# A hybrid decoder step on eight cores: x by column groups, early output-weight chunks, one load queue in the first block, queries' tiles in three chunks

## The edit

- x is laid out as group, part, tile, column instead of tile, column. A load of an x tile lands in three pieces per partition. The weight ring lies now over x's first two groups and part of the third.
- Parameters, x and the first block's quarters are all issued by SyncE, in one order; the small constants are issued by GpSimd after the fourth x tile. ScalarE issues none of them.
- The first ten quarters' remainders are made by VectorE, the later ones by GpSimd as before.
- The first block's two u tiles advance together, one x tile at a time. Setup arithmetic of VectorE is moved: some ahead of x, some behind the row sums.
- Chunks 0 to 2 of the output weights are loaded when the last u tile is done, under the last gate tiles. GpSimd rounds all three and makes two of their remainders; y's two remainders are made by VectorE.
- The queries' x tiles are split in chunks 4 to 6 of keys and values (4, 6, 6 tiles) instead of 4 to 8 (4, 3, 3, 3, 3).

```diff
-XQ_TILES = [range(0), range(0), range(0), range(0, 4), *[range(n, n + 3) for n in range(4, KT, 3)]]
+XQ_TILES = [range(0), range(0), range(0), range(0, 4), range(4, 10), range(10, KT), range(0), range(0)]
-W_AT_X = {0: 0, 1: 1, 3: 2, 5: 3, 7: 4, 9: 5, 11: 6, 13: 7}
+W_AT_X = {0: 1, 2: 2, 3: 3, 6: 4, 7: 5, 10: 6, 11: 7, 14: 8, 15: 9}
+LOW_DVE = 10
+EARLY = 3
+PART = KT * P // 4
...
-    xh = sb("xh", [P, KT, NT], F32R, z)
...
+    xs = sb("xs", [P, GROUPS, 2, KT, TG], F32R, z)
+    z.close()
+
+    wraw = sb("wraw", [P, RING, KT, P])
+    wsp = sb("wsp", [P, RING, 2, KT, P], F32R)
...
# SyncE
+        sp.dma_start(prm[:], t["prm"]).then_inc(S["par_in"], 16)
+        n = 0
         for k in range(KT):
-            sp.dma_start(xland[:, k, :], t["x_t"][:, k, :]).then_inc(X_IN[k], 16)
-            if k % 2 and k >= KT // 2 - 1:
+            sp.dma_start(xland[:, :, 1, k, :], by_group(t["x_t"][:, k, :])).then_inc(X_IN[k], 16)
+            if k in (0, 1, 3, 6, 8, 10, 12, 14):
                 load_quarter(n)
                 n += 1
         for n in range(n, BLOCKS * BQ):
             load_quarter(n)
+        sp.wait_ge(S["w_used"], used(BLOCKS - 1, 1))
+        for c in range(EARLY):
+            load_chunk(c)
         sp.wait_ge(S["w_used"], BLOCKS * 4 * NQ)
...
# GpSimd
+        pool.wait_ge(S["w_split"], LOW_DVE)
+        for n in range(LOW_DVE, BLOCKS * BQ):
             hi, lo = quarter_parts(n)
             pool.wait_ge(S["w_hi"], n + 1)
             pool.tensor_tensor(lo, raw[:, n % RAWQ, :], hi.bitcast(F32), ALU.subtract).then_inc(S["w_split"], 1)
...
+        def low(c):
+
+            pool.wait_ge(S["c_hi"], c + 1)
+            raw_c, hi, lo = flat(wraw[:, c % RING]), flat(wsp[:, c % RING, 0]).bitcast(F32), flat(wsp[:, c % RING, 1])
+            for n in range(0, KT * P, PART):
+                op = pool.tensor_tensor(lo[:, n:n + PART], raw_c[:, n:n + PART], hi[:, n:n + PART], ALU.subtract)
+            op.then_inc(S["c_lo"], 1)
...
+        high(0)
+        high(1)
+        pool.wait_ge(S["conv_lo"], 3 * (BLOCKS - 1) + 2)
+        low(0)
+        y_high(0)
+        low(1)
+        y_high(1)
+        high(2)
...
# TensorE
+        def first_products():
+
+            for j in range(NQ):
+                pe.wait_ge(S["w_split"], AT[0, 1, j] + 1)
+                for k in range(j * QK, j * QK + QK):
+                    pe.wait_ge(S["x_lo"], k + 1)
+                    for tile in range(2):
+                        for n, (wp, xp) in enumerate(PASSES):
+                            for g in range(GROUPS):
+                                op = pe.matmul(ps[:, 3 * tile + g, 0:TG], qsp[:, RANK[0, tile, j] % NQ, wp, k % QK, :],
+                                               xs[:, g, xp, k, :], start=(k == 0 and n == 0), stop=(k == KT - 1 and n == 2))
...
# VectorE
         for k in range(KT):
             x_tile(k)
+            if k in W_AT_X:
+                low_quarters(W_AT_X[k])
...
                     if s == 2:
                         last_inputs(0)
-                    if s == 3:
+                    if s == 4:
                         y_low(0)
-                    if s == 4:
-                        low(0)
                         last_inputs(1)
             if i == BLOCKS - 1:
                 last_inputs(2)
+                y_low(1)
                 return
...
         def last_recur():
 
-            low(1)
             own.wait()
```

More of the change, by code:

```diff
@@ L145, in program @@
     z = ExitStack()
-    xh = sb("xh", [P, KT, NT], F32R, z)
[L147 to L150, removed]
-    z.close()
+    xland = sb("xland", [P, GROUPS, 2, KT, TG], where=z)
+    z.close()
+    z = ExitStack()
+    xs = sb("xs", [P, GROUPS, 2, KT, TG], F32R, z)
+    z.close()
+    wraw = sb("wraw", [P, RING, KT, P])
+    wsp = sb("wsp", [P, RING, 2, KT, P], F32R)
     z = ExitStack()
@@ L161, in program @@
     biasb = sb("biasb", [P, 2, 2 * NB, 2 * OWN])
-    wsp = sb("wsp", [P, RING, 2, KT, P], F32R)
-    wraw = sb("wraw", [P, RING, KT, P])
     z = ExitStack()
@@ L183, in program, with by_group @@
     xsum = cv[:, 0, :]
+    def by_group(ap):
+        return ap.rearrange("p (g n) -> p g n", g=GROUPS)
     xsq = [cv[:, k, :] if k < 2 else (h, rc)[k // 2 % 2][:, k % 2, :] for k in range(KT)]
@@ L231, in program @@
              "bias_sb bias_out blk_out root_in root_done dve_step act_step u_read g_read gs_ready gt_ready cv_ready conv_hi "
-             "conv_lo ri_done r_read i_read i_turned w_ready root oc_ready state_out y_ready y_out0 y_out1 y_in0 y_in1 stage_hi stage_lo stage_lo_pool "
+             "conv_lo ri_done r_read i_read i_turned w_ready root oc_ready state_out y_ready y_out0 y_out1 y_in0 y_in1 stage_hi stage_lo "
              "wraw0 wraw1 wraw2 wraw3 c_hi c_lo c_used c_read o_sq o_acc norm_mm acc_ready xres_in x1_ready x1_hi x1_sq x1_lo xq_hi xq_lo x1_sum "
@@ L307, in load_quarter @@
         def load_quarter(n):
-            sp.wait_ge(S["w_split"], n - RAWQ + 1)
+            if n >= RAWQ:
+                sp.wait_ge(S["w_split"], n - RAWQ + 1)
             sp.dma_start(raw[:, n % RAWQ, :], quarter(n)).then_inc(RAW[n % RAWQ], 16)
@@ L314, in load_chunk @@
             sp.dma_start(wraw[:, c % RING], t["w_b"][c]).then_inc(WRAW[c % RING], 16)
-        n = RAWQ
+        sp.dma_start(prm[:], t["prm"]).then_inc(S["par_in"], 16)
+        n = 0
         for k in range(KT):
-            sp.dma_start(xland[:, k, :], t["x_t"][:, k, :]).then_inc(X_IN[k], 16)
-            if k % 2 and k >= KT // 2 - 1:
+            sp.dma_start(xland[:, :, 1, k, :], by_group(t["x_t"][:, k, :])).then_inc(X_IN[k], 16)
+            if k in (0, 1, 3, 6, 8, 10, 12, 14):
                 load_quarter(n)
@@ L328, in _ @@
             sp.dma_start(yland[:, tiles, :], y_t[:, tiles, :]).then_inc(S[f"y_in{n}"], 16)
-            load_chunk(n)
-        for c in range(len(Y_PARTS), CHUNKS):
+        for c in range(EARLY, CHUNKS):
             load_chunk(c)
@@ L343, in _ @@
         pool.memset(eps[:], EPS).then_inc(S["eps_ready"], 1)
+        pool.wait_ge(X_IN[3], 16)
+        pool.dma_start(ohx, t["onehot"]).then_inc(S["tab_in"], 16)
+        pool.dma_start(tab[0:NBUCKET, :], t["table"]).then_inc(S["tab_in"], 16)
+        pool.dma_start(ident[:], t["ident"]).then_inc(S["const_in"], 16)
+        for dst, src in ((keep, "keep"), (halo, "halo"), (nsk, "sinks"), (nsks, "sinks_s")):
+            pool.dma_start(dst[:], t[src]).then_inc(S["mask_in"], 16)
         def flat(ap):
@@ L352, in high @@
             pool.tensor_scalar(flat(wsp[:, c % RING, 0]), flat(wraw[:, c % RING]), 1.0, 1.0, ALU.mult, ALU.mult).then_inc(S["c_hi"], 1)
-        for n in range(BLOCKS * BQ):
+        pool.wait_ge(S["w_split"], LOW_DVE)
+        for n in range(LOW_DVE, BLOCKS * BQ):
             hi, lo = quarter_parts(n)
@@ L357, in _, with y_high @@
             pool.tensor_tensor(lo, raw[:, n % RAWQ, :], hi.bitcast(F32), ALU.subtract).then_inc(S["w_split"], 1)
-        pool.wait_ge(S["w_used"], BLOCKS * 4 * NQ)
-        for n, tiles in enumerate(Y_PARTS):
-            pool.wait_ge(S[f"y_in{n}"], 16)
[L361 to L366, removed]
+        def low(c):
[4 more added lines that the diff above has]
+            op.then_inc(S["c_lo"], 1)
+        def y_high(n):
+            pool.wait_ge(S[f"y_in{n}"], 16)
+            pool.tensor_scalar(flat(yh[:, Y_PARTS[n], :]), flat(yland[:, Y_PARTS[n], :]), 1.0, 1.0, ALU.mult, ALU.mult).then_inc(S["stage_hi"], 1)
+        high(0)
[6 more added lines that the diff above has]
+        high(2)
         pool.wait_ge(S["y_ready"], 2 * BLOCKS)
-        pool.wait_ge(S["stage_lo"], 3)
+        pool.wait_ge(S["stage_lo"], 4)
+        pool.wait_ge(S["c_used"], 6)
         pool.dma_start(x1[:], t["x_t"][:, :, T0:NT]).then_inc(S["xres_in"], 16)
@@ L454, in quarter_products @@
             for k in range(j * QK, j * QK + QK):
-                if x[:2] == (0, 0):
-                    pe.wait_ge(S["x_lo"], k + 1)
                 for n, (wp, xp) in enumerate(PASSES):
                     for g, c in enumerate(cols):
-                        op = pe.matmul(ps[:, bank + g, 0:c.stop - c.start], qsp[:, RANK[x] % NQ, wp, k % QK, :], (xh, xl)[xp][:, k, c],
+                        op = pe.matmul(ps[:, bank + g, 0:c.stop - c.start], qsp[:, RANK[x] % NQ, wp, k % QK, :], xs[:, c.start // TG, xp, k, c.start % TG:TG],
                                        start=(k == 0 and n == 0), stop=(k == KT - 1 and n == 2))
@@ L466, in quarter_products @@
                     gates(x[0] - 1, (k - 5) // 2, (k - 5) % 2)
-        for segment in SEGMENTS:
+        def first_products():
[8 more added lines that the diff above has]
+                                               xs[:, g, xp, k, :], start=(k == 0 and n == 0), stop=(k == KT - 1 and n == 2))
+                        if k % QK == QK - 1:
+                            op.then_inc(S["w_used"], 1)
+            pe.wait_ge(S["tab_ready"], 1)
+            pe.matmul(ps[0:NH, RB_, 0:BW], tab, ohx, start=True, stop=True).then_inc(S["bias_mm"], 1)
```

(53 more changed lines are left out.)

## What the kernel has to compute

```python
# layer A (RG-LRU), D = 2048, 1024 prompt rows + 8 single-row samples
xn = rmsnorm(x, g_pre)
u, gate = split(xn @ w_in)                    # 2048 x 4096
conv = causal 4-tap convolution of u
r, i = sigmoid(conv @ w_r), sigmoid(conv @ w_i)   # 8 blocks of 256
h = scan(a(r), sqrt(1 - a*a) * i * conv)
x = x + rmsnorm((h * silu(gate)) @ w_out, g_post)
# shared k, v of x; layer B: sliding-window attention with sinks and a shared bias
k, v = split(rmsnorm(x, g_kv) @ w_kv)
q, gate = split(rmsnorm(x) @ w_qg)
x = x + rmsnorm((attend(q, k, v) * silu(gate)) @ w_out)
```

## The kernel as it stood

| what | value |
|---|---|
| two timed runs | 997.14 and 1091.77 us |
| profiled execution, its time | 995.45 us |
| its span (slowest core) | 993.6 us |
| TensorE matmul busy | 939.1 us, 95% |
| VectorE busy | 651.7 us, 66% |
| ScalarE busy | 508.6 us, 51% |
| GpSimd busy | 311.7 us, 31% |
| the chain that ended last: TensorE, VectorE, ScalarE | 87%, 7%, 2% |
| DMA, mean over the span | 140 GB/s |

### One profiled run, no edit

One profiled execution on the slowest core, in us unless ns is written; L12 is line 12 of the kernel. 1 busy time (PEld: TensorE's weight loads), 2 busy tenths in 40 slices (PEclk: granted clock), 3 DMA queues, 4 the chain that ended last, 5 costly groups with the idle time before them and its releaser, 6 DMA issues.

```text
span 993.6 us, 16020 instructions; the slowest of 8 cores (982.3 to 993.6 us)
## 1 busy us (share of the span) xinstructions
PE 939.1 (95%) x6576; PEld 914.2 (92%) x6576; DVE 651.7 (66%) x939; ACT 508.6 (51%) x797; POOL 311.7 (31%) x200
## 2 busy tenths in 40 slices
PE   3999999999999999999999979897988999999995
PEld 3999999999999999999999869897988888889995
DVE  4978394672852943736727796455885877878694
ACT  5923725536337245255363563445653765756572
POOL 1336182452452532634524450000102242423000
PEclk9999999999999999999999989899998999999998
DMA  8613033234232332312312367964279656456561
GB/s 261 205 55 107 22 95 104 79 96 105 66 102 79 96 96 75 107 53 65 96 64 75 123 238 143 254 252 160 80 270 249 223 204 248 170 212 212 174 250 44
DMA packets 44406, 139.44 MB, mean 140 GB/s; under 512 B 4835, under 2 KB 12332, under 8 KB 34988
## 3 DMA queue, kind: packets, MB, share of 16 engines
q1 hardware_dynamic: 33552, 123.33, 38.3%
q0 software_dynamic: 1840, 6.85, 3.6%
q10 hardware_dynamic: 8940, 8.23, 2.6%
HBM read 134.82 MB, written 7.76 MB: 143 GB/s over the span
## 4 chain that ended last, share of the span: by engine, by line
PE 87%; DVE 7%; ACT 2%; issue 2%; DMA 1%; ACTq 0%; POOL 0%; DVEq 0%
PE ps L459 42%; PE ps L500 19%; PE ps L493 14%; PE ps L446 8%; PE ps L585 2%; DVE xl L963 1%; PE ps L604 1%; DVE cv L971 1%; DMA raw<-in_w_a 1%; DVE wsp L1163 1%; PE ps L595 1%; DVE cv L1076 0%; DVE h L1072 0%; ACT wsp L734 0%; ACT xh L683 0%
## 5 line engine op out<-in xcount | busy, mean ns | idle before, releaser
L459 PE MATMUL ps<-xh,qsp 128*128 128x342 f32 (+1 forms) x2048 | 386.3, 312 | 17.4 <-DVE xl L963 16.0
L459 PEld LDWEIGHTS ps<-xh,qsp 128*128 128x128 f32 x2048 | 331.3, 190 | 19.2 <-issue 14.5
L357 POOL TENSOR_TENSOR qsp<-raw,qsp 128x512 fp32r<-128x512 f32 x128 | 210.9, 1655 | 319.9 <-ACT qsp L677 318.5
L459 PE MATMUL ps<-xl,qsp 128*128 128x342 f32 (+1 forms) x1024 | 235.6, 311 | 0.0
L1163 DVE TENSOR_TENSOR wsp<-wraw,wsp 128x2048 fp32r<-128x2048 f32 x72 | 166.3, 2312 | 57.8 <-ACT wsp L734 57.0
L734 ACT ACTIVATE wsp<-wraw 128x2048 fp32r<-128x2048 f32 x70 | 133.9, 1914 | 108.1 <-PE ps L500 64.5
L459 PEld LDWEIGHTS ps<-xl,qsp 128*128 128x128 f32 x1024 | 178.1, 190 | 0.0
L677 ACT ACTIVATE qsp<-raw 128x512 fp32r<-128x512 f32 x128 | 78.3, 625 | 193.3 <-PE ps L459 147.8
L493 PE MATMUL ps<-yh,wsp 128*128 128x258 f32 x768 | 147.2, 293 | 13.9 <-DVE wsp L1163 7.1
L500 PE MATMUL ps<-xq,wsp 128*128 128x260 f32 x1024 | 134.0, 290 | 5.7 <-DVE xq L1232 5.7
L493 PEld LDWEIGHTS ps<-yh,wsp 128*128 128x128 f32 x768 | 125.4, 199 | 15.0 <-DVE wsp L1163 7.5
(11 more groups left out here) (190 smaller groups left out, 870.1 us busy)
## 6 DMA issues: line engine op xcount, KB each, us to landing
wraw<-in_w_b SPq DMA_DIRECT2D x72, 1024.0 KB, 5.9
raw<-in_w_a SPq DMA_DIRECT2D x125, 256.0 KB, 3.0
xland<-in_x_t SPq DMA_DIRECT2D x16, 513.0 KB, 14.8
raw<-in_w_ri SPq DMA_DIRECT2D x16, 256.0 KB, 2.6
bias_blk<-bias_row ACTq DMA_DIRECT2D x8, 512.0 KB
biasb<-bias_blk POOLq DMA_DIRECT2D x4, 1024.0 KB, 9.6
x<-in_x_t POOLq DMA_DIRECT2D x1, 2064.0 KB, 34.4
y_t<-gs ACTq DMA_DIRECT2D x14, 129.0 KB, 3.3
```

The lines of the kernel that those rows point to most:

```text
L357: pool.tensor_tensor(lo, raw[:, n % RAWQ, :], hi.bitcast(F32), ALU.subtract).then_inc(S["w_split"], 1)
L459: op = pe.matmul(ps[:, bank + g, 0:c.stop - c.start], qsp[:, RANK[x] % NQ, wp, k % QK, :], (xh, xl)[xp][:, k, c], start=(k == 0 and n == 0 ...
```

## On the chip

Faster: a run takes 0.67% less time than it did.

The changed kernel takes 991.97 us (median of 27 runs) where the kernel before takes 998.74 us (26 runs): a ratio of 0.9933, with a 95% interval of 0.9921 to 0.9944. That is 6.8 us off, where 15 us were forecast. The profiled execution took 993.0 us, its slowest core 991.2 us.

What follows compares the result with a forecast made beforehand. TensorE, 95% busy, was taken to bound the kernel; opening 4, handover 6 and queries 5 us sum to 15 us off the 997 us of the faster run before, giving 982 us, range 971 to 993.

Steps and rivals of the forecast that it cites:

- the queries' 5 us: Ahead of the query products: x tiles done two chunks sooner remove most of the 5.7 us wait for the last remainder, 5 us.
- The opening's 4 us: At the kernel's start: one load queue starts TensorE near 11 us and recovers part of a later 2.1 us wait, 4 us.
- The handover's 6 us: Handover to the output weights, 560 to 600 us: early chunks save 4 us of idle time and 2 us of clock.
- Ten more remainders on VectorE: In the opening: VectorE, which releases the x tiles, takes over ten quarter remainders of about 0.6 us each.
- The way to the other side: Slower end, 1005 us: opening held up 8 us, handover costs 5, queries give back 5; slower by over 2% 0.04.

## Looking back

### Why the prediction was wrong

The direction was right and the size wrong: 15 us were forecast and 6.8 us measured. Of the three gains, the queries' 5 us came (5.9 us). The opening's 4 us didn't: it lost 4.4 us, the first r/i gate product coming at 102.8 instead of 98.4 us, and this is the main cause of the shortfall. The handover's 6 us didn't come by the forecast way either; what the slowest cores gained in that stage, about 6.6 us, is another wait that went, for a weight chunk that landed late, so that the total is nearer to the forecast than its steps are, by luck.

The device time is that of the slowest core. Before the change the slowest were the four cores with the late chunk. For them the stages' gains and losses add up to 5.9 (queries) + 6.6 (output weights) - 4.4 (opening) - 0.7 (layer A's later blocks) - 0.3 (keys and values) = 7.1 us, an estimate from one execution of each kernel. The mean span of the slowest core over 19 executions before and 27 after fell by 7.0 us.

**The opening was taken to gain 4 us.** This is the step that failed, by 8 us. The prediction counted what an earlier start and a shorter later wait would bring. The first product did come earlier, but at 12.9 instead of 13.6 us and not near 11 us. Two things that the change moved ate it:

- *x in three pieces.* The new layout cuts each row of an x tile's load from 4,104 to three times 1,368 bytes. With this shape alone put into the kernel before, the loads of 12 to 36 us fell from 302 to 264 GB/s, the sums of x's squares of each row (the row sums), with which TensorE ends the first products, came 3.9 us later and the kernel took 1001.99 us against 999.29, a ratio of 1.0030 (1.0012 to 1.0048). In the changed kernel the row sums came only 1.1 us later, so, if the two add up, the rest of the opening's edits brought 2.8 us and the three pieces took them and more. The Trainium skill, "DMA: Bandwidth & Descriptors", section Specifications, gives 512 bytes as the smallest transfer at line rate; by that figure 1,368 bytes would cost nothing, and here the measured rates decide against it.
- *The softplus polynomial.* This small chain of VectorE operations on 16 columns was put between the diagonals and the copy of rstd, where TensorE waits for the result. The prediction passed over it as setup arithmetic that is moved. With the polynomial back in VectorE's idle time ahead of the row sums, the stage from the row sums to the first gate product fell from 36.2 to 33.2 us and the kernel took 988.99 us, a ratio to the kernel before of 0.9894 (0.9864 to 0.9923) instead of 0.9933.

A third suspect, the place of the fourth weight quarter in the queue, isn't a cause of its own: moved ahead of two x tiles it was there in time, and the row sums still came at 66.7 us, against 66.6 without the move, since the wait went to later quarters and x tiles. With this move and the polynomial back in its place together the kernel took 988.59 us, 0.9892 of the kernel before (0.9866 to 0.9919), no better than with the polynomial alone.

**Ten more remainders on VectorE** were named as a danger for x. No wait for them beyond the first shows in the trace. They took 0.69 us each, where 0.6 us were expected, and the x remainders became shorter, 1284 instead of 1556 ns, now that GpSimd computes nothing beside them (VectorE's remainders in the opening, before and after):

```profile
L963 DVE SCALAR_TENSOR_TENSOR xl<-xland,prm,xh 128x1026 fp32r<-128x1026 f32 x16 | 24.9, 1556 | 7.0 <-ACT cv L688 6.1 <-ACT h L688 0.8
```

```profile
L1011 DVE SCALAR_TENSOR_TENSOR xs<-xland,prm,xs 128x1026 fp32r<-128x1026 f32 x16 | 20.5, 1284 | 6.9 <-ACT cv L723 6.4 <-ACT h L723 0.3 <-ACT rc L723 0.2
```

The Trainium skill, "SBUF — State Buffer", section Who interferes with whom, says that a VectorE instruction with two SBUF inputs contends with a GpSimd instruction that reads SBUF. The trace agrees: the polynomial's seven steps, beside GpSimd's remainders, took 4.50 us in the changed kernel, and 1.43 us where GpSimd was idle. Undoing the ten remainders alone wasn't tried.

**The handover was taken to gain 6 us** from the 7.1 us of waits for the weight chunks' remainders and the lower clock behind them. This step failed too. Of the 7.1 us only 3.2 stood at the handover; the other 3.9 us stood at 638.5 us, 47 us later, for a chunk that landed late. At the handover itself nothing was gained: TensorE came to the last two tiles, which need the last recurrence, 40.7 us after the last gate product before the change and 40.9 us after it. The waits for weights gave way to 7.0 us of waits for y's remainders (in the slowest core), and though VectorE ended the recurrence 1.8 us sooner (38.9 instead of 40.7 us after the last gate product), TensorE came 2.1 us behind that end. With GpSimd rounding y's second part ahead of a chunk's remainder TensorE came 39.7 us after the last gate product, the stage took 116.9 us and the kernel 989.95 us (a ratio of 0.9900, 0.9865 to 0.9935). The forecast had said that part of the wait would come back later; it all came back.

The whole stage, from the last gate product to the token sum behind the output weights, still fell from 120.9 to 118.0 us in the mean of eight cores. All of it lies in the four cores whose chunk landed late: they took 123.3 to 125.5 us, the other four 117.0 to 117.3 us, and after the change all take 117.3 to 118.9 us. The late chunk's wait, 3.0 to 3.9 us and a lower clock behind it (0.66 from 635 to 645 us in the slowest core), is in none of the 40 cores of the five profiles that carry the change. It is in half of the cores, or more, of the three that don't: four of eight before the change, four with x in three pieces alone, six with the queries' split alone. Two parts of the change can have removed it: the first three chunks are loaded early, and the 2064 KB load of x for the residual starts at 622 to 631 us instead of 600 to 604. They weren't tried apart.

**The queries were taken to gain 5 us.** The gap ahead of the first query product closed from 6.0 to 0.1 us. Done alone in the kernel before, the split of the queries' tiles in three earlier chunks gave 994.07 us, a ratio of 0.9948 (0.9914 to 0.9982) to the kernel before, against 0.9933 for the whole change. By these figures most of the measured gain comes from it, and the rest of the change nets little: what the slowest cores gain at the output weights and what all cores lose in the opening nearly cancel.

**The way to the other side** named three-piece loads and ten remainders in the opening at 8 us, and GpSimd's remainders at the handover at 5 us. The opening's loss was real at about half the price, though the polynomial, which was not named, made 3 us of it. The handover's stage lost only 0.9 us, in the four cores without the late chunk.

Left open: which part of the change removed the late chunk's wait, and why only some cores had it; and what took the loads of the opening from the 264 GB/s of three pieces alone to the 248 GB/s of the changed kernel (one queue for all loads was not tried alone).

### What to carry to other kernels

A wait closed at the end of a chain brings its whole length only if nothing else ends just behind it: follow the next engine to its own end before the wait is counted as gain. Before a sum of waits is put down to a stage, see at what time each of them stands, and whether the other cores have it too: the slowest core sets the time, and a wait that only some cores have can be worth more than the means say. When a layout is changed for one stage's sake, look at what it does to the rows of the loads that fill it, where the loads set the pace. And small setup arithmetic that is moved has a price where it lands, if a waiting engine stands behind it.

### What the runs showed of the hardware

- Rows of 1,368 instead of 4,104 bytes in the kernel before (the last piece first, nothing else changed) took the loads from 302 to 264 GB/s and, in the cores shown, the DMA engines' busy share from 0.98 or 0.99 to 0.91 or 0.93: the engines were idle more, not only slower.
- Eleven small linked VectorE operations on 16 columns cost 5.2 us beside GpSimd's remainders (74.1 to 79.3 us) and about 2.3 us without (62.4 to 64.7 us, with the polynomial ahead of the row sums).
- A stop of TensorE for 4.1 us was followed by a mean granted clock of 0.64 in the 4 us from 30 to 34 us, and the stop alone tells only part of what it cost.
- In the same 25 us (610 to 635 us of the kernel before) four cores drew 173 to 201 GB/s and the other four 322 to 337, all with a DMA busy share of 0.99 or 1.00: the busy share doesn't tell the rate. The 2064 KB load that GpSimd issued beside them took 33 to 34 us in those four and 23 to 24 us in the others.
